# A hybrid decoder step on one core: thirteen written-out tiles become a loop of two, and one projection and one split change places

**Trace summary.** The page is one execution under the profiler, slowest core; times in us unless marked ns, Lnnn a source line. Parts: engine busy times, 40 slices in busy tenths (PEclk is TensorE's granted clock), DMA queues, the critical chain, the costliest instruction groups (busy, mean ns, idle before and its releaser), DMA issues.

```text
span 963.9 us, 21703 instructions
## 1 busy us (share of the span) xinstructions
PE 890.4 (92%) x8701; PEld 619.6 (64%) x8701; DVE 693.7 (72%) x2124; ACT 399.4 (41%) x1096; POOL 98.4 (10%) x125
## 2 busy tenths in 40 slices
PE   1597689999999999999999999999999999999977
PEld 1583357585857667675758585766757575856755
DVE  5999858576685949585857768594958586776673
ACT  6786434343424344343434342434434343433311
POOL 1455101010100001010101010000101010101000
PEclk9799699999999999999999999999999999997776
DMA  9640102020202001020202020200102020101220
GB/s 378 239 176 1 66 1 88 1 90 1 89 1 88 3 35 54 1 89 1 89 1 89 1 88 1 89 2 33 58 2 88 1 89 1 48 2 45 80 109 24
DMA packets 15219, 56.47 MB, mean 59 GB/s; under 512 B 3569, under 2 KB 5001, under 8 KB 13840
## 3 DMA queue, kind: packets, MB, share of 16 engines
q1 hardware_dynamic: 14832, 55.02, 15.1%
q10 hardware_dynamic: 288, 0.07, 0.0%
HBM read 44.30 MB, written 10.78 MB: 57 GB/s over the span
## 4 chain that ended last, share of the span: by engine, by line
PE 71%; DVE 21%; ACT 3%; issue 3%; DMA 1%; SPq 0%; DVEq 0%
PE bank L516 19%; PE bank L517 18%; PE bank L518 18%; DVE flex L1413 4%; PE bank L667 3%; DVE bank L1407 2%; PE bank L601 2%; DVE flex L409 2%; PE bank L714 2%; PE bank L691 1%; PE bank L687 1%; DMA w_out_lo<-in_w 1%; DVE flex L1318 1%; PE bank L653 1%; DVE flex L408 1%
## 5 line engine op out<-in xcount | busy, mean ns | idle before, releaser
L516 PE MATMUL bank<-u_hi,w_in_hi_lo 128*128 128x128 f16 (+1 forms) x1288 | 209.7, 215 | 14.1 <-DVE w_in_hi_lo L1557 13.9
L517 PE MATMUL bank<-u_lo,w_in_hi_lo 128*128 128x128 f16 (+1 forms) x1288 | 209.4, 215 | 0.0
L518 PE MATMUL bank<-u_hi,w_in_hi_lo 128*128 128x128 f16 (+1 forms) x1288 | 209.4, 215 | 0.0
L516 PE MATMUL bank<-w_in_hi_lo,u_hi 128*128 128x512 f16 (+3 forms) x528 | 176.9, 343 | 1.1 <-ACT win_q L970 0.9
L517 PE MATMUL bank<-w_in_hi_lo,u_hi 128*128 128x512 f16 (+3 forms) x528 | 176.6, 343 | 0.0
L518 PE MATMUL bank<-w_in_hi_lo,u_lo 128*128 128x512 f16 (+3 forms) x528 | 176.6, 343 | 0.0
L516 PEld LDWEIGHTS bank<-u_hi,w_in_hi_lo 128*128 128x128 f16 x1288 | 124.6, 99 | 26.2 <-DVE w_in_hi_lo L1557 14.0
L517 PEld LDWEIGHTS bank<-u_lo,w_in_hi_lo 128*128 128x128 f16 x1288 | 124.5, 99 | 0.2
L518 PEld LDWEIGHTS bank<-u_hi,w_in_hi_lo 128*128 128x128 f16 x1288 | 124.5, 99 | 0.0
L516 PE MATMUL bank<-w_out_hi,ogT_hi 128*128 128x512 f16 x256 | 98.0, 383 | 0.0
L517 PE MATMUL bank<-w_out_lo,ogT_hi 128*128 128x512 f16 x256 | 98.0, 383 | 0.0
(11 more groups left out here) (270 smaller groups left out, 1811.1 us busy)
## 6 DMA issues: line engine op xcount, KB each, us to landing
xT<-in_xT SPq DMA_DIRECT2D x16, 512.0 KB, 4.5
x_rows<-in_xq SPq DMA_DIRECT2D x16, 512.0 KB
flex<-in_w SPq DMA_DIRECT2D x4, 2048.0 KB, 9.9
flex<-in_xq SPq DMA_DIRECT2D x16, 512.0 KB, 3.6
out_y<-flex SPq DMA_DIRECT2D x16, 512.0 KB, 2.6
w_out_lo<-in_w SPq DMA_DIRECT2D x2, 2048.0 KB, 10.1
w_out_hi<-in_w SPq DMA_DIRECT2D x1, 2048.0 KB, 10.2
w_out_hi<-in_w SPq DMA_DIRECT2D x1, 1088.0 KB, 7.2
```

Of the source, the lines that this page charges most:

```text
L516: nc.tensor.matmul(out, a_hi, b_hi, start=start and i == 0, stop=False)
L517: nc.tensor.matmul(out, a_hi, b_lo, start=False, stop=False)
L518: mm = nc.tensor.matmul(out, a_lo, b_hi, start=False, stop=stop and i == last)
```

**Starting point.**

- median of 3 runs: 965.42 us (965.03 to 965.73)
- the profiled execution: 965.73 us, of which the span from first to last instruction is 963.90 us
- TensorE, busy in the span: 890.4 us, 92%
- VectorE: 693.7 us, 72%
- ScalarE: 399.4 us, 41%
- GpSimd: 98.4 us, 10%

**Computes.**

```python
u = rmsnorm(x, norm_in)
gq, gk, gv, g_gate, g_low, sq, sk, sv, s_gate = split(u @ w_in)
log_a = log_sigmoid(g_low @ w_gate_up + b_gate) / 16          # forget gate
# gated linear attention, 4 heads: S_t = diag(a_t) S_{t-1} + k_t v_t^T ; o_t = q_t S_t
o_gla = rmsnorm(scan(gq, gk, gv, log_a), gla_norm)
# sliding window attention, 8 query heads on 2 key heads, window 128, a learned sink per head
p = softmax(concat([q @ k_window.T, sink]))[..., :-1]
o_swa = p @ v_window
h = x + concat([o_gla * silu(g_gate), o_swa * silu(s_gate)]) @ w_out
y = rmsnorm(h, norm_f)
```

**Modification.** Two things are changed. First, `iterations` no longer writes the body out for every tile. Tile 0 is written out, the tiles 1 to 12 are six turns of a loop whose body holds two tiles, and the tiles 13 and 14 are written out again. Each of the five engines has such a loop with a counter of its own. In it the values that waits compare with, and the addresses of SyncE's DMAs, are computed in registers from the counter.

Second, the order in the body is changed at two places, for tiles 1 to 14: TensorE does `values` 0 and 1 ahead of the projection sklow and not behind it, and VectorE does `split_v` ahead of `assemble_leaves` and not behind `take_gv`.

```diff
         def iterations(eng, body):
-            for n in range(NT - 1):
+            body(Tile(0))
+            with eng.Fori(0, (NT - 4) // 2) as j:
+                body(Tile(1, j))
+                body(Tile(2, j))
+            for n in range(NT - 3, NT - 1):
                 body(Tile(n))
...
                 turn_probs(t, 1)
                 scores(t, 1)
+                values(t, 0)
+                values(t, 1)
                 if not early:
                     proj(nxt, "sklow")
-                values(t, 0)
-                values(t, 1)
                 turn_probs(t, 2)
...
                 take_pt(t, 3)
+                if not early:
+                    split_v(nxt)
                 assemble_leaves(t)
                 denominators(t)
                 assemble_levels(t)
                 if not early:
                     take_gv(nxt)
-                    split_v(nxt)
```

**Forecast.** TensorE was taken as the bound, busy 56.28 of 57 us mid-kernel, with VectorE arriving together at L1. 965.73 + 15.7 (order) + 3.6 (registers) + zero (branches) = 985.0, less 0.3 for the median: 984.7 us; range 972 to 1003.

**After the run.**

| | before | after |
|---|---|---|
| median of the runs, us | 965.22 (964.79 to 965.73, 4 runs) | 992.87 (990.93 to 996.91, 4 runs) |
| profiled execution; its span, us | 965.73; 963.9 | 992.05; 990.3 |
| tile period, written-out tile 13, us | 52.30 | 53.36 |
| tile periods in the loop, us | (no loop) 52.29 | 53.42 to 53.66, and 55.53 to 57.44 behind each jump back |

The account below looks back on a forecast made before the run.

Parts of the forecast that it names:

- The likeliest case: Whole kernel: the order costs as worked out and the loop little, 979 to 991 us, chance 0.58.
- jumps dearer: Whole kernel: jumps or registers cost more than forecast, 991 to 1006 us, chance 0.22; beyond that 0.05.
- split_v moved up: VectorE ahead of assemble_leaves: five operations delay L1, lengthening tiles 1 to 14 by 1.12 us each, 15.7 us.
- not slower: Second half of the tile: time given back behind take_gv if turn_out hung on VectorE, 965.4 to 955 us; chance 0.05.
- Partly hidden: VectorE from z to assemble_leaves: 0.67 us idle absorbs part of split_v, leaving 0.45 us a tile, 975.6 us; chance 0.10.
- values 0 and 1 ahead of sklow: TensorE's hand-over of the probabilities loses its cover: 0.3 us a tile alone, nothing beside split_v's delay.
- The rule of the greater of two: At L1: the two moves together cost max(0.3, 1.12) us a tile, not 1.42.
- 0.8 and 0.4: TensorE's waits: values would wait on VectorE's line 1428 twice a tile, about 0.8 and 0.4 us.
- The loop, on registers: Register operations behind waits in the loop's tiles: 0.3 us a tile, 3.6 us in 12 tiles.
- The loop, on branches: Five jumps back per engine: zero cost, TensorE's 5.4 us of products cover the instruction fetch; without cover 18 us.
- My rival: At the loop's end: jumps not covered, TensorE stands still 3 us each, five times, 15 us on top, 1000 us.
- a stop ahead of 638 in every second tile: TensorE in the changed kernel's profile: such a stop would mark the jump's cost.

Follow-up runs that it names:

- split_only: Kernel before, all tiles written out, with only split_v moved ahead of assemble_leaves: 979.55 us, ratio to before 1.0145.
- order_only: Changed kernel with the loop written out, so both moves of the order and no loop: 979.18 us, ratio to before 1.0149.
- head_slot0: Changed kernel with TensorE's loop padded to begin at the start of a 256-instruction block of its program: 981.91 us, ratio to before 1.0185.
- loop_only: Kernel before with the loop added and its old order kept: 977.44 us, ratio to before 1.0128.
- hinted: Changed kernel with a prefetch hint for the closing branch as first instruction of each turn, on every engine: 996.08 us, ratio to before 1.0310.

**Why the prediction was right, and where it was not.**

The direction, the range (972 to 1003) and the mechanism of the order held. The likeliest case's own range (979 to 991) missed by 2 us, and what came was the case beside it, jumps dearer, by a mechanism that is not quite that rival's. One term, the branches, was wrong; two others were too large (15.7 for 15.0, 3.6 for 1.9) and hid a part of it, which is luck.

**split_v moved up: 1.12 us a tile, 15.7 in all.** Measured 53.36 - 52.29 = 1.07 a tile, 15.0 over 14 tiles (periods 1 to 14 sum to 732.23 us before and 747.23 with the order). It held, with its place: L1 waits on 1352 in 14 tiles, 0.8 us each, as written (0.5 to 0.8). It was not given back behind `take_gv`, so the rival "not slower" fell: line 718 waits twice, as before. "Partly hidden" fell too: the small idle pieces ahead of `assemble_leaves` gave back 0.05 of 1.12.

**values 0 and 1 ahead of sklow: 0.3 alone, nothing beside the other.** The rule of the greater of two held to the last digit (split_only and order_only both 53.36). The size was too high: it is 0.14, since the second hand-over took 0.07 us and not 0.14, and my sign "0.8 and 0.4" in the list of waits was wrong in its second part (0.7 and 0.2).

**The loop, on registers: 0.3 a tile.** In the changed kernel the seven loop tiles without a jump ahead take 1.13 us more than 7 x 53.36, 0.16 each; 12 of that kind make 1.9 us where I had 3.6. What the loop without stops costs in all is 3.4 us by the spans (979.9 of head_slot0 against 976.5 of order_only) and 2.9 by the sums of the periods (750.11 - 747.23), of which 0.8 is `turn_low` being late at the jumps. The term was nearly twice too large, and near to the loop's cost without stops only because it stood in for what I had put at zero.

**The loop, on branches: "I take zero, since the products run long enough to cover it".** This is the step that failed. The cover for the jump is there, and works: `turn_low` comes in time. What it doesn't cover is a second fetch, which starts only 0.65 to 0.96 us behind the branch's end and which TensorE needs 13 products later, at the end of the block into which the head happened to fall: 9.3 us of stops, and behind one of the five a fall of the clock. The five tiles behind a jump take 280.17 us, 13.4 more than 5 x 53.36. My rival had the price (3 us each; measured 2.2 to 2.6 a jump, 4.1 once) but the wrong place, the jump instead of what follows it, and the wrong condition: it isn't decided by how far ahead of the jump products are queued, but by where the loop begins in its block. My sign, a stop ahead of 638 in every second tile, would have found 0.5 us in all there and missed the rest. The other, "wrong if the stop at the jump is longer than 1 us", is met by the stops that the jumps cause (1.63 to 2.14 us), though none of them is at the jump.

**The sum.** Without stops head_slot0 gives 981.9, 2.8 under the 984.7; the stops of 11 us put the result 8.2 above it.

What stays open: why the first stop of 1.92 us was followed by a lower clock and the second, of 2.14, was not. loop_only shows the same: 0.62 in the four microseconds behind its first stop, 1.00 behind the other four, and in hinted the first is dearest too (57.50 us), so it is no accident of one run, but no run takes the two apart. The runs of the changed kernel and of hinted scatter by some 6 us, those of order_only and head_slot0 by 2 to 2.5; stops whose clock falls come and go would do that, and this is only argued.

**What to carry to other kernels.**

Where two engines arrive at a hand-over together, neither shows a wait, and work added to either ahead of it is paid almost in full (here 1.07 of 1.12 us): compare the two arrival times before moving anything, and look for work to take out there. Two edits that delay the two sides of one hand-over cost the greater here, not the sum. Of a loop, ask not only whether work covers the jump, but where the first code block behind the head ends. Here a stop with no releaser 32 instructions into the body went when the head was moved within its block, which was worth 11 of the loop's 14 us.

**What the runs showed that I had not expected.**

- The head's place in its 16 KB block decided the cost of a loop: five stops of 1.63 to 2.14 us with the head some 32 instructions before the block's end, none with it at slot 0 or 96, with 80 and 81 packets of code where the changed kernel has 80. The second packet behind a jump starts only after the branch is done (0.65 to 0.96 us behind its end).
- A hint for the way back removed nothing (996.08 us against 992.87), and in the first tile behind the loop, which took 55.41 us, VectorE stood still for 1.92 us.
- TensorE's branch record is 3.38 to 3.72 us where the branch is taken and 0.08 where it is not; on the other four engines it is 0.04 to 0.07 either way.
- One stop of 1.92 us was followed by 4 us at a granted clock of 0.59, and 4.1 us were added to its tile; behind four others of 1.63 to 2.14 us it was 2.2 to 2.6.
- 1,527 more instructions over five engines, most of them on registers, cost 0.16 us a tile in the tiles with no jump ahead of them: the engines ran them almost wholly beside their work.
